# Order of the high and low matmuls in the gate and up products of a split feed-forward

**Profile.** How to read it: one execution, slowest core, us unless ns; L and a number is a source line. 1 busy time by engine, 2 the same in 40 slices (tenths; PEclk the granted TensorE clock), 3 DMA queues, 4 the chain that set the end, 5 groups by cost and what they waited for, 6 DMA issues and landing times. The chain is left out here.

```text
span 2255.4 us, 32449 instructions
## 1 busy us (share of the span) xinstructions
PE 2168.2 (96%) x13626; PEld 1867.6 (83%) x13626; DVE 1362.3 (60%) x1566; ACT 957.6 (42%) x1078; POOL 164.9 (7%) x93
## 2 busy tenths in 40 slices
PE   6999999999999998999999999999999999889999
PEld 4887788888888856888888898888988897878888
DVE  4357845766665353666656675666666676636665
ACT  3312423545544333444444463444444465234443
POOL 0066500000000000000100101000100012001000
PEclk8999999999999999999999999999999998999999
DMA  8327914455455412455555433554455442124552
GB/s 330 112 94 308 410 48 146 176 186 186 165 189 186 159 38 75 152 193 195 188 192 195 152 131 142 194 195 169 175 195 189 149 169 94 40 75 161 190 195 80
DMA packets 52529, 373.10 MB, mean 165 GB/s; under 512 B 5776, under 2 KB 6800, under 8 KB 7888
## 3 DMA queue, kind: packets, MB, share of 16 engines
q1 hardware_dynamic: 51632, 367.78, 44.8%
q0 software_dynamic: 800, 3.93, 0.5%
HBM read 370.64 MB, written 1.05 MB: 165 GB/s over the span
## 5 line engine op out<-in xcount | busy, mean ns | idle before, releaser
L482 DVE TENSOR_TENSOR ring_r<-ring,AR_r 128x2048 fp32r<-128x2048 f32 x270 | 619.6, 2300 | 282.4 <-ACT AR_r L476 282.3
L476 ACT ACTIVATE AR_r<-ring 128x2048 fp32r<-128x2048 f32 x274 | 522.2, 1910 | 312.0 <-PE PS L379 195.0
L358 PE MATMUL PS<-AR_r 128*128 128x512 f32 x2240 | 533.2, 390 | 0.0
L358 PEld LDWEIGHTS PS<-AR_r 128*128 128x128 f32 x2240 | 415.5, 188 | 83.1
L362 PEld LDWEIGHTS PS<-AR_r,ring_r 128*128 128x128 f32 x2240 | 287.2, 191 | 10.9
L362 PE MATMUL PS<-AR_r,ring_r 128*128 128x256 f32 x2240 | 290.6, 283 | 0.0
L534 ACT ACTIVATE AR<-PS 128x512 f32<-128x512 f32 x140 | 83.7, 598 | 420.9 <-PE PS L362 420.9
L377 PE MATMUL PS<-AR_r 128*128 128x512 f32 x616 | 241.3, 392 | 0.0
L378 PE MATMUL PS<-ring_r,AR_r 128*128 128x512 f32 x616 | 241.2, 392 | 0.0
L379 PE MATMUL PS<-AR_r 128*128 128x512 f32 x616 | 240.2, 390 | 0.0
L379 PEld LDWEIGHTS PS<-AR_r 128*128 128x128 f32 x616 | 116.1, 188 | 24.8
(11 more groups left out here) (386 smaller groups left out, 3055.3 us busy)
## 6 DMA issues: line engine op xcount, KB each, us to landing
ring<-stream SPq DMA_DIRECT2D x346, 1024.0 KB, 4.8
X<-xt SPq DMA_DIRECT2D x1, 2048.0 KB, 9.4
AR<-bias POOLq DMA_DIRECT2D x1, 1536.0 KB, 7.0
AR<-pt POOLq DMA_DIRECT2D x2, 512.0 KB, 3.8
out<-X SPq DMA_DIRECT2D x4, 256.0 KB, 2.1
SM<-small SPq DMA_DIRECT2D x1, 545.0 KB, 4.3
AR<-invc SPq DMA_DIRECT2D x1, 512.0 KB, 15.3
X<-negl POOLq DMA_DIRECT2D x1, 512.0 KB, 6.2
```

What stands on the lines that cost most here:

```text
L358: pe.matmul(PS[:, (6, 4)[half] + j, :], block(w_hi_of(tag, i + half), j, k), X_PARTS[:, k, :], start=(k == 0), stop=False, skip_group_chec ...
L476: act.activation(w_hi_of(tag, i), ring[:, n % SLOTS, :], ACT.Identity).then_inc(split_hi, 1)
L482: dve.tensor_tensor(RING_R[:, n % SLOTS, :], ring[:, n % SLOTS, :], w_hi_of(tag, i), ALU.subtract).then_inc(split_lo, 1)
```

**Old kernel.**

- time, median of 3 runs: 2256.95 us (2256.87 to 2257.27)
- the profiled execution's own time: 2257.27 us
- its span in the trace: 2255.4 us
- mean granted TensorE clock: 0.987
- TensorE matmul busy: 2168.2 us, 96% of the span
- TensorE weight loads busy: 1867.6 us, 83%
- VectorE busy: 1362.3 us, 60%
- ScalarE busy: 957.6 us, 42%
- DMA: 373.10 MB, mean 165 GB/s

**Task.**

```python
def swiglu(h, w_in, w_out):
    a, b = jnp.split(h @ w_in, 2, axis=-1)
    return (jax.nn.silu(a) * b) @ w_out
...
def swiglu_2(x, wg, wu, wd):
    return (jax.nn.silu(x @ wg) * (x @ wu)) @ wd
...
def first_block(...):
    for l in range(DEPTH):                       # DEPTH = 2, D_MODEL = 1024, 256 tokens
        ...
        x = x + g1 * rmsnorm(y_lat, norm_g[l, 1])
        f_lat = swiglu(rmsnorm(x, norm_g[l, 2]) * (1.0 + sc2) + sh2, ffn_w_in[l], ffn_w_out[l])
        x = x + g2 * rmsnorm(f_lat, norm_g[l, 3])
        if need_ctx:                             # layer 0 only: the same for the 256 context tokens
...
def second_block(...):
    for i in range(DEPTH):
        x = layer_norm(DN_ALPHA * x + 0.5 * swiglu_2(x, ffn1_wg[i], ffn1_wu[i], ffn1_wd[i]), ln_g[i, 0], ln_b[i, 0])
        ...
        x = layer_norm(DN_ALPHA * x + 0.5 * swiglu_2(x, ffn2_wg[i], ffn2_wu[i], ffn2_wd[i]), ln_g[i, 2], ln_b[i, 2])
        x = x + jax.nn.sigmoid(x @ ple_wg[i] + ple_bg[i]) * (p[i] @ ple_wp[i])
    return x
```

**Patch.** In `gate_up` the loop over the two banks becomes the outer one, and within a bank each feature tile gives its wide matmul and at once its narrow one. Before, all sixteen wide matmuls of a chunk ran first, the bank changing with every one, and the sixteen narrow ones followed. The operands, their sizes, the waits and the signal stay.

```diff
--- before.py
+++ after.py
@@ -352,15 +352,13 @@
                         pe.wait_ge(ffn_gated, steps + (g0 + step))
                     elif c or step > 1:
                         pe.wait_ge(ffn_gate_taken, steps + (c * (FF_STEPS - 1) + step - 1))
-                    block = lambda ap, j, k: ap[:, k * 256 + j * P:k * 256 + (j + 1) * P]
-                    for k in range(DT):
-                        for j in range(2):
-                            pe.matmul(PS[:, (6, 4)[half] + j, :], block(w_hi_of(tag, i + half), j, k), X_PARTS[:, k, :],
-                                      start=(k == 0), stop=False, skip_group_check=True)
-                    for k in range(DT):
-                        for j in range(2):
-                            ins = pe.matmul(PS[:, (6, 4)[half] + j, 0:T], block(RING_R[:, n % SLOTS, :], j, k), X_HI[:, k, :],
-                                            start=False, stop=(k == DT - 1), skip_group_check=True)
+                    for j in range(2):
+                        bank = (6, 4)[half] + j
+                        for k in range(DT):
+                            w = slice(k * 256 + j * P, k * 256 + (j + 1) * P)
+                            w_hi, w_lo = w_hi_of(tag, i + half)[:, w], RING_R[:, n % SLOTS, w]
+                            pe.matmul(PS[:, bank, :], w_hi, X_PARTS[:, k, :], start=(k == 0), stop=False, skip_group_check=True)
+                            ins = pe.matmul(PS[:, bank, 0:T], w_lo, X_HI[:, k, :], start=False, stop=(k == DT - 1), skip_group_check=True)
                     ins.then_inc(multiplied, 1)
 
             def down(d, i, last, r):
```

**Estimate beforehand.** The prediction took TensorE to bound the feed-forward stages; 2240 pairs of 227 + 119 = 346 ns sum to 775 us before and after, a difference of 0, giving 2257 us, range 2251 to 2264.

**After the run.** Change in run time: +0.51%.

The changed kernel takes 2266.28 us (median of 12 runs, 2263.54 to 2276.73) beside 2257.14 us before (12 runs, 2254.29 to 2264.89). The ratio is 1.0051, 95% interval 1.0037 to 1.0066: about 0.5% slower, 9 us by the medians and 11.5 us by the ratio (8 to 15 us by its interval). The forecast was no change.

The account below looks back on a forecast made before the run.

Parts of the forecast that it names:

- TensorE bounds these stages, and only the distance of starts counts.: Feed-forward stages: no idle time before the 2240 wide and 2240 narrow matmuls, so only distances between successive starts count.
- Repeating the bank costs nothing.: Edited matmuls: a run of narrow ones on one bank still advances by 0.12 us, so repeating the bank adds nothing.
- A turn from narrow to wide costs no more than a narrow slot, so a pair takes 227 + 119 = 346 ns.: Edited matmuls: a single narrow one seems to cover a wide one's load, 0.12 us, so a pair keeps 346 ns.
- the sum built on it, a difference of 0: Edited lines: 2240 pairs take 775 us before and after the change, a difference of 0.
- The way to a slower end that was named.: Edited pairs: wide load only partly hidden under the narrow matmul ahead, 10 ns a pair, 22 us, 2279 us; slower: chance 0.16.
- The way to a faster end that was named.: Edited pairs: narrow load gets more room under a wide matmul, saving at most 13 ns, 29 us; faster: chance 0.12.

**Why the prediction of no change was wrong.**

**The main cause.** Alternating a wide matmul (512 columns) with a narrow one (256) costs 353.3 ns a pair where long runs of each cost 346.7. Over the 140 chunks of the gate and up products the starts of the two kernels add up to 778.2 us before and 789.7 us after, 11.5 us more. The down product behind them, itself unchanged, took 2.3 us more. The measured ratio of 1.0051 is 11.5 us (8 to 15 us by its interval). Both halves of the change were run alone. With the bank in the outer loop and the widths kept in blocks of eight the same chunks took 781.0 us, and the kernel 1.0018 of the time before. With the widths alternating over different banks they took 790.9 us, and the kernel 1.0068. In full alternation with both kinds at 512 columns the longer distances were gone. So it is the alternation of widths, and not the repeated bank, that makes the kernel slower.

**TensorE bounds these stages, and only the distance of starts counts.** Right. No idle time appeared ahead of the edited matmuls in either kernel, and 13.8 of the 17.2 us between the two profiled executions lie in the distances between starts, 11.5 in the edited lines and 2.3 in the down product behind them.

**Repeating the bank costs nothing.** Right, though the prediction had seen it for narrow matmuls alone. Wide matmuls on one bank start 227 ns apart, as they do on alternating banks; narrow ones 120 ns apart.

**A turn from narrow to wide costs no more than a narrow slot, so a pair takes 227 + 119 = 346 ns.** This step failed, and the sum built on it, a difference of 0; a pair in alternation took 353.3 ns. The prediction looked at the slot in front of the turn, from the weight load at 1006.09 to the wide matmul at 1006.21, and found the usual 0.12 us. The cost comes behind the turn, in the slots of the wide matmuls. The trace of the kernel before already held it. The prediction took its wide pitch, 3.63 us per sixteen, from a chunk that follows wide matmuls, and so has no turn in front of it. The next chunk begins at 1006.21 behind narrow ones, and its sixteen wide matmuls take 1009.86 - 1006.21 = 3.65 us. Here are the row ahead of the first chunk and the row that ends the wide run of the second:

```profile
1000.44 0.39 PE L379 MATMUL PS<-AR_r 128*128 128x512 f32 x1
...
1009.86 2.08 PE L362 MATMUL PS<-AR_r,ring_r 128*128 128x256 f32 x16
```

The single distances show it more clearly. Here is the timeline right after a narrow run, with the wide matmuls of the down product:

```profile
1011.78 0.40 PE L377 MATMUL PS<-AR_r 128*128 128x512 f32 x1
1012.01 0.40 PE L378 MATMUL PS<-ring_r,AR_r 128*128 128x512 f32 x1
1012.25 0.39 PE L379 MATMUL PS<-AR_r 128*128 128x512 f32 x1
1012.47 0.40 PE L377 MATMUL PS<-AR_r 128*128 128x512 f32 x1
1012.71 0.39 PE L378 MATMUL PS<-ring_r,AR_r 128*128 128x512 f32 x1
1012.94 0.39 PE L379 MATMUL PS<-AR_r 128*128 128x512 f32 x1
...
1013.62 0.39 PE L379 MATMUL PS<-AR_r 128*128 128x512 f32 x1
...
1014.07 0.39 PE L378 MATMUL PS<-ring_r,AR_r 128*128 128x512 f32 x1
```

The first five slots take 1012.94 - 1011.78 = 1.16 us, 232 ns each, and the next three 1013.62 - 1012.94 = 0.68 us, 227 each. All ten take 1014.07 - 1011.78 = 2.29 us; behind the changed order they took 2.33 us. The medians behind such a turn in the gate and up chunks are 233, 236, 228, 233 and 231 before they settle at 227: 26 ns more, of which the first narrow slots of the next turn (113 and 119) give back 8. Over a run of sixteen that is less than 2 ns each, too little to see in a mean. Before the change only the second chunk of a step and the down product had such a turn in front of them; with sixteen turns a chunk, every wide slot is one behind a turn.

**The way to a slower end that was named.** It put 10 ns a pair on a weight load hidden only partly under a narrow matmul, and 22 us in all. The size was of the right order (6.6 ns a pair), and the place was not borne out, as an exposed wide load would lengthen the slot of the narrow matmul ahead of it: the slot of the narrow matmul got shorter, 117 ns on average for 120, and the wide slot grew, 237 for 227. With the narrow matmul lengthened to 384 columns, 175 ns, alternation still cost 407 ns a pair where settled blocks have 400. So the loss does not need a narrow slot as short as the 0.12 us from a load's start to its matmul. The trace records a load itself as 0.19 us, longer than 175 ns, so a cost tied to the weight load is not excluded.

**The way to a faster end that was named.** It gave a narrow load more room under a wide matmul. The narrow slots did shrink, by 3 ns on average, and the wide ones grew by 10.

**Alternation of high and low weights.** Not a cause by itself: with all matmuls at 512 columns in the changed order every start came 227 ns after the last, and a chunk took 7.259 us, 32 x 227.

**A rule by the number of columns alone.** The page "TensorE: Matmul & The Clock Gate" of the Trainium skill, section "Back-to-back issue gap", gives an isolated gap of columns / 2.4 + 2.5 ns; for 512 columns that is an estimate of 215.8 ns. The traces show 227 ns in a settled run of the split matmuls and 237 when widths alternate, and the measured values decide here. A sum from that formula gives one number for a matmul whatever stands next to it, and would have forecast no difference between the two orders either.

**What stays open.** What inside TensorE makes the slots behind a change of width longer was not found; a weight load that is only partly hidden is one candidate. The cost follows no simple count: a round trip between the widths costs 18 to 20 ns with runs of eight or sixteen, 3 ns in twos and 6 to 7 ns one by one; the order of two wide and two narrow ones took 780.2 us for the same chunks and 1.0005 of the time before. The profiled execution of the changed kernel was 5.7 us longer outside the edited lines than that of the kernel before. Of these, 2.3 us are the slots of the down product behind the changed order. The other 3.4 us go with a mean clock of 0.985 against 0.987, 12 us more at 1.2 GHz, none of it in the gate and up chunks; nothing ties that to the order of the matmuls.

**What to carry to other kernels.**

In a stage where TensorE never waits, keep matmuls of one width together, or, as the run here allows, alternate them in twos; strict alternation of 512 and 256 columns made the gate and up chunks 1.5% longer (5.641 against 5.558 us), while the bank order cost nothing. A changed order also reaches the unchanged matmuls behind it. Before calling a reorder neutral, look at the single distances between starts on both sides of a turn and not at the mean of a run, and multiply what is found there by the new number of turns. Don't compare busy sums of single lines when a change interleaves them.

**What the runs showed of the hardware that was not expected.**

- The distance from a matmul's start to the next depends on its neighbours' widths over several instructions: behind a run of narrow ones, the slots of wide ones are 233, 236, 228, 233 and 231 ns and only then 227; behind a run of wide ones, those of narrow ones are 113 and 119 and then 120. Behind strict alternation it takes ten wide slots (241, 237, 233, 236, 224, 231, 236, 228, 233, 231) to settle.
- Under strict alternation the distances repeat with a period of three pairs (wide 233, 241, 236; narrow 117, 120, 113), on one bank or two. With a narrow matmul of 384 columns the period is two pairs (wide 231 and 233, narrow 175).
- Two wide and two narrow ones in turn lose almost nothing (348 ns a pair), one and one lose 6 to 7 ns.
